# Prompt attentions by pairs of heads, a shorter inverse and 32-row strips for the samples' state, in a two-layer hybrid decode step

### What does this kernel compute?

```python
def token_mixing(h, pos, past, keep, l, P):
    proj = h @ P['w_in'][l]
    ya, shift_new, wkv_new = rwkv7_mixer(pa, past['shift'], past['wkv'], l, P)
...
    yb = dilated_window_attention(qb, k_all, v_all, past['swa_k'].shape[1]).reshape(b_, t_, W_B)
...
    o_lat = latent_attention(q_lat, q_rope, ckv_all, krope_all, past['ckv'].shape[1])
    yc = jnp.einsum('bthc,chv->bthv', o_lat, kv_up[..., DNOPE:]).reshape(b_, t_, W_C)
    gates = jax.nn.sigmoid(pg + P['b_gate'][l]).reshape(b_, t_, N_BRANCH, D_MODEL)
    m = (gates[:, :, 0] * (ya @ P['w_branch_a'][l]) + gates[:, :, 1] * (yb @ P['w_branch_b'][l])
         + gates[:, :, 2] * (yc @ P['w_branch_c'][l]))

# dilated_window_attention, one block of 128 queries, group g
s = jnp.einsum('bqhd,bqjhd->bqhj', qb[:, :, g], kg).astype(jnp.float32) * scale
p = jnp.exp(s - lse[..., None])
outs.append(jnp.einsum('bqhj,bqjhd->bqhd', p, vg.astype(jnp.float32)))

# rwkv7_recurrence, one token
sa = jnp.einsum('bhvk,bhk->bhv', s, -kk_t)
s = (s * w_t[:, :, None, :] + sa[..., None] * (kk_t * a_t)[:, :, None, :] + v_t[..., None] * k_t[:, :, None, :])
```

### What was edited?

- `prompt`: 8 steps of two heads instead of 16 of one. The three score matmuls of a head of branch B alternate with those of the head on the other 64 partitions; the value matmuls alternate between the two 64-column halves of the output. Both heads' softmaxes are transposed into one bank. The matmuls dealt between are 9 a pair (branch B) and 11 a pair (branch C) instead of 5 and 6 a head; the rest comes around the last pair.
- The copies of the transposed softmax and of the values out of PSUM go from VectorE to ScalarE, one for both heads.
- RWKV: the half of the inverse that is not transposed is no longer computed in the last step of each chunk.
- `sample_states`: one 64-row matmul over 512 columns (all 8 samples) becomes two 32-row matmuls over 256 columns (4 samples each), four strips of rows in all; the masked operands are half as wide.

```diff
@@ blocks, levels (TensorE)
-                each(lambda R, m: mm(ps[R, 2, col(m, 128)], Q[R, m, 1], X4[R, m]))
+                if g < 4:
+                    each(lambda R, m: mm(ps[R, 2, col(m, 128)], Q[R, m, 1], X4[R, m]))
...
-                    each(lambda R, m: mm(ps[R, bank, col(m, 128)], W[R, m, 1], Gs[R, m]))
+                    if i < 2:
+                        each(lambda R, m: mm(ps[R, bank, col(m, 128)], W[R, m, 1], Gs[R, m]))
@@ sample_states (TensorE)
-                    for R in (slice(0, 64), slice(64, 128)):
-                        mm(ps[R, m, :], VB[0][R, 4 + m], ue[R], True, False)
-                    for R in (slice(0, 64), slice(64, 128)):
-                        q = mm(ps[R, m, :], KDr[0][R, m], ve[R], False, True)
+                    strips = [(ps[32 * i - 32 * (i % 2):32 * i - 32 * (i % 2) + 64, 2 * (m % 2) + i % 2, 256 * (m // 2):256 * (m // 2) + 256],
+                               slice(32 * i, 32 * i + 32)) for i in range(4)]
+                    for out, four in strips:
+                        mm(out, VB[0][four, 4 + m], ue[four], True, False)
+                    for out, four in strips:
+                        q = mm(out, KDr[0][four, m], ve[four], False, True)
@@ sample_states (VectorE)
-                        q = dve.tensor_tensor(UV[:, m % 2, x], a.unsqueeze(1).to_broadcast([P, NB, DH]), bm, ALU.mult)
+                        q = dve.tensor_tensor(UV[:, m % 2, x], a.unsqueeze(1).to_broadcast([P, 4, DH]), bm, ALU.mult)
@@ prompt (TensorE)
+                def values(q):
+                    t, m = q // 4, q % 4
+                    pe.wait_ge(S["prompt_pt"], base + q + 1)
...
+                    for i in range(t + 1):
+                        for r in range(2):
+                            hd = 2 * m + r
+                            last = mm(ps[64 * r:64 * r + 64, 5, P * (q % 2):P * (q % 2) + P], rows[:, i, hd * 64:hd * 64 + 64], PTp[r][:, i, :], i == 0, i == t)
...
+                for q in range(8):
+                    if q:
+                        pe.wait_ge(S["prompt_s"], 2 * (base + q))
+                    scores(q // 4, q % 4)
+                    deal(DEAL_PAIR[tag][0], cap)
+                    if q:
+                        values(q - 1)
+                    deal(DEAL_PAIR[tag][1], cap)
+                    turns(q)
@@ scores of branch B (TensorE)
-                    for g in range(3):
-                        col = (n % 2) * 1024 + g * 256
-                        o = ps[:, col // 512, col % 512:col % 512 + (t + 1) * P]
-                        q = mm(o, qT[r0:r0 + 64, 4 * g + hd // 2, t * P:t * P + P], kT[r0:r0 + 64, hd // 2, 0:(t + 1) * P])
+                    for g in range(3):
+                        for r in range(2):
+                            R, at = slice(64 * r, 64 * r + 64), 1024 * r + 256 * g
+                            q = mm(ps[:, at // 512, at % 512:at % 512 + (t + 1) * P], qT[R, 4 * g + m, t * P:t * P + P], kT[R, m, 0:(t + 1) * P])
@@ prompt (ScalarE, new)
+                for q in range(8):
+                    gates_out(complete(dealt_in_pairs(tag, q, 0), "gate"))
+                    for r in range(2):
+                        act.wait_ge(S["prompt_nm"], 2 * (base + q) + r + 1)
+                        shares = scores(r, (q // 4 + 1) * P)
+                        act.activation(shares, shares, ACT.Exp, scale=scale, bias=sml[:, 2 + r:3 + r], accum_out=sml[:, 4 + r:5 + r]).then_inc(S["prompt_e"], 1)
...
+                    gates_out(complete(dealt_in_pairs(tag, q, 1), "gate"))
+                    if q:
+                        finish(q - 1)
+                    act.wait_ge(S["prompt_T"], base + q + 1)
+                    n = q // 4 + 1
+                    act.activation(PTpair[:, :, 0:n, :], ps[:, 4, :].rearrange("p (r i k) -> p r i k", r=2, i=2)[:, :, 0:n, :], ACT.Copy).then_inc(S["prompt_pt"], 1)
```

More of the change, by code:

```diff
@@ L90, in constants @@
     both = lambda a: np.concatenate([a, a]) * 1.0
-    put("bmask", both(t[:, None] // TS == np.arange(NB)[None, :]))
+    put("bmask", both(t[:, None] // TS % 4 == np.arange(4)[None, :]))
     put("ist", (np.arange(P)[:, None] % 64 == t[None, :]) * 1.0)
@@ L157 @@
 LAST_BANK = 6
-FFN0, DOWN0, PROMPT0 = {"f1": 0, "f2": KF}, {"f1": 0, "mix": KD + 2, "f2": 2 * KD + 6}, {"swp": 0, "mlp": 2 * H}
+FFN0, DOWN0, PROMPT0 = {"f1": 0, "f2": KF}, {"f1": 0, "mix": KD + 2, "f2": 2 * KD + 6}, {"swp": 0, "mlp": H}
 NSLOT = 3
-DEAL_ROWS, DEAL_QK, DEAL_SW, DEAL_LAT, DEAL_UNIT, DEAL_ROPE, DEAL_HEAD, DEAL_ML = 1, 16, 5, 6, 3, 16, 2, 6
+DEAL_ROWS, DEAL_QK, DEAL_LAT, DEAL_UNIT, DEAL_ROPE, DEAL_HEAD = 1, 16, 6, 3, 16, 2
+DEAL_PAIR = {"swp": (5, 4), "mlp": (6, 5)}
 HEAD = 3
@@ L195, with dealt_in_pairs @@
 N_DEAL = 2 * (64 + 32) + 64
-DEAL_AT = {"sw": DEAL_QK, "lat": 96}
+DEAL_AT = {"swp": DEAL_QK, "lat": 96}
 DEAL_AT["units"] = DEAL_AT["lat"] + DEAL_LAT
 DEAL_AT["heads"] = DEAL_AT["units"] + 6 * DEAL_UNIT + DEAL_ROPE
-DEAL_AT["ml"] = DEAL_AT["heads"] + 8 * DEAL_HEAD + 2
+DEAL_AT["mlp"] = DEAL_AT["heads"] + 8 * DEAL_HEAD + 2
+def dealt_in_pairs(tag, q, part):
+    return DEAL_AT[tag] + sum(DEAL_PAIR[tag]) * q + sum(DEAL_PAIR[tag][:part])
 def complete(steps, kind):
@@ L356, in build @@
         Gs, X4, RHS, U, RH = [cut(big, 5632 + 256 * i, 4, CHUNK) for i in range(5)]
-        UV = big[:, 3840:5888].rearrange("p (i x b v) -> p i x b v", i=2, x=2, b=NB)
+        UV = big[:, 3840:4864].rearrange("p (i x b v) -> p i x b v", i=2, x=2, b=4)
         VB = [cut(ring, 8192 + 512 * i, 8, CHUNK) for i in range(2)]
@@ L373, in build @@
         PTp = [cut(ring, 10392 + 256 * i, 2, P) for i in range(2)]
+        PTpair = ring[:, 10392:10904].rearrange("p (r i k) -> p r i k", r=2, i=2)
         vrow = cut(ring, 10904, 2, W_A)
@@ L681, in _ @@
                     elif b in (2, 3):
-                        pool.wait_ge(S["prompt_y"], 2 * H + 16)
+                        pool.wait_ge(S["prompt_y"], 2 * H)
                         pool.wait_ge(S["ml_prep"], 1)
@@ L1143, in bc_proj @@
                         deal(DEAL_QK // 8)
[L1145 to L1170, removed]
@@ new lines, in prompt, with turns @@
+            def prompt(tag, scores, rows, cap):
+                base = PROMPT0[tag]
+                def values(q):
+                    t, m = q // 4, q % 4
+                    pe.wait_ge(S["prompt_pt"], base + q + 1)
+                    if q >= 2:
+                        pe.wait_ge(S["prompt_y"], base + q - 1)
+                    for i in range(t + 1):
+                        for r in range(2):
+                            hd = 2 * m + r
+                            last = mm(ps[64 * r:64 * r + 64, 5, P * (q % 2):P * (q % 2) + P], rows[:, i, hd * 64:hd * 64 + 64], PTp[r][:, i, :], i == 0, i == t)
+                    last.then_inc(S["prompt_o"], 1)
+                def turns(q):
+                    for r in range(2):
+                        pe.wait_ge(S["prompt_p"], 2 * (base + q) + r + 1)
+                        for i in range(q // 4 + 1):
+                            last = tr(ps[:, 4, 256 * r + i * P:256 * r + i * P + P], Pc[r][:, i * P:i * P + P])
+                    last.then_inc(S["prompt_T"], 1)
+                for q in range(8):
[7 more added lines that the diff above has]
+                    turns(q)
+                left = cap - begun[0]
+                deal(left // 2, cap)
+                values(7)
+                deal(left, cap)
@@ L1174, in sw_prompt, with scores @@
                 pe.wait_ge(S["roots"], ROOTS["y"])
[L1176 to L1180, removed]
-                    for g in range(3):
-                        col = (n % 2) * 1024 + g * 256
-                        o = ps[:, col // 512, col % 512:col % 512 + (t + 1) * P]
-                        q = mm(o, qT[r0:r0 + 64, 4 * g + hd // 2, t * P:t * P + P], kT[r0:r0 + 64, hd // 2, 0:(t + 1) * P])
-                    q.then_inc(S["prompt_mm"], 1)
-                prompt(0, scores, PBv, DEAL_SW, DEAL_AT["lat"])
+                def scores(t, m):
+                    for g in range(3):
+                        for r in range(2):
+                            R, at = slice(64 * r, 64 * r + 64), 1024 * r + 256 * g
+                            q = mm(ps[:, at // 512, at % 512:at % 512 + (t + 1) * P], qT[R, 4 * g + m, t * P:t * P + P], kT[R, m, 0:(t + 1) * P])
+                            if g == 2:
+                                q.then_inc(S["prompt_mm"], 1)
+                prompt("swp", scores, PBv, DEAL_AT["lat"])
             def sw_sample():
-                pe.wait_ge(S["prompt_y"], 16)
+                pe.wait_ge(S["prompt_y"], H)
                 pe.wait_ge(S["br_ev"], KD)
@@ L1367, in ml_prompt, with scores @@
                 pe.wait_ge(S["ql_ev"], 1)
[L1369 to L1372, removed]
+                def scores(t, m):
                     w = (t + 1) * P
-                    mm(ps[:, n % 2, 0:w], qcT[0:96, hd, t * P:t * P + P], kfull[0:96, hd, 0:w]).then_inc(S["prompt_mm"], 1)
-                prompt(2 * H, scores, vrow, DEAL_ML, N_DEAL)
```

(108 more changed lines are left out.)

4 lines of the change are left out of this document (2 added, 2 removed).

### What does the profiler show before the change?

One profiled execution on the slowest core, in us unless ns is written; L12 is line 12 of the kernel. 1 busy time (PEld: TensorE's weight loads), 2 busy tenths in 40 slices (PEclk: granted clock), 3 DMA queues, 4 the chain that ended last, 5 costly groups with the idle time before them and its releaser, 6 DMA issues.

```text
span 2646.9 us, 53321 instructions
## 1 busy us (share of the span) xinstructions
PE 2569.3 (97%) x23204; PEld 2076.2 (78%) x23204; DVE 1363.5 (52%) x2975; ACT 535.4 (20%) x1185; POOL 67.3 (3%) x92
## 2 busy tenths in 40 slices
PE   7999999999999999999999999999999999999998
PEld 6999856656666667999999997566566666689998
DVE  4663553446452472656376545533455435727654
ACT  2110231122432121311021112311324211221010
POOL 0000000000000110000000000000000001100000
PEclk9999999999999999999999999999999999999999
DMA  6445678631972369443554456685429614794443
GB/s 227 146 113 142 226 253 320 224 115 57 373 307 91 120 254 375 140 150 103 143 160 128 120 168 244 231 309 192 157 93 378 251 65 163 283 340 149 135 110 86
DMA packets 260552, 505.69 MB, mean 191 GB/s; under 512 B 9760, under 2 KB 198560, under 8 KB 245216
## 3 DMA queue, kind: packets, MB, share of 16 engines
q1 hardware_dynamic: 251616, 330.83, 38.0%
q0 software_dynamic: 8704, 171.45, 17.6%
HBM read 491.95 MB, written 140.85 MB: 239 GB/s over the span
## 4 chain that ended last, share of the span: by engine, by line
PE 90%; DVE 4%; ACT 2%; DMA 1%; issue 1%; PEld 0%; SPq 0%; DVEq 0%
PE ps L709 84%; PE ps L712 6%; DMA ring<-in_f_wu_dram 1%; DMA big<-in_cache_swa_k_dram 1%; ACT big L1804 1%; PEld ps L709 0%; DVE reg L1976 0%; ACT reg L1804 0%; DVE x L1968 0%; DVE reg L2257 0%; SPq L573 0%; DVE big L2391 0%; DVE reg L2556 0%; ACT reg L1696 0%; ACT big L1697 0%
## 5 line engine op out<-in xcount | busy, mean ns | idle before, releaser
L709 PE MATMUL ps<-reg 128*128 128x160 f32 (+12 forms) x4584 | 537.1, 293 | 4.2 <-DVE sml L2460 1.8
L709 PEld LDWEIGHTS ps<-reg 128*128 128x128 f32 (+5 forms) x4584 | 469.9, 163 | 52.4 <-issue 36.2
L709 PE MATMUL ps<-h,ring 128*128 128x320 f32 (+2 forms) x1984 | 455.8, 379 | 19.6 <-DMA ring<-in_f_wu_dram 13.8
L709 PE MATMUL ps<-reg,ring 128*128 128x160 f32 (+1 forms) x3040 | 458.9, 306 | 0.0
L709 PEld LDWEIGHTS ps<-reg,ring 128*128 128x128 f32 x3040 | 426.3, 189 | 16.6 <-issue 6.4
L709 PEld LDWEIGHTS ps<-h,ring 128*128 128x128 f32 (+1 forms) x1984 | 322.7, 190 | 104.7 <-issue 28.0
L709 PE MATMUL ps<-ring,h 128*128 128x512 f32 (+3 forms) x896 | 246.4, 468 | 0.0
L709 PEld LDWEIGHTS ps<-big,ring 128*128 128x128 f32 (+1 forms) x2112 | 202.7, 166 | 37.1 <-issue 27.1
L709 PE MATMUL ps<-big,ring 128*128 128x160 f32 (+2 forms) x2112 | 227.5, 278 | 3.7 <-DVE big L2391 3.2
L709 PEld LDWEIGHTS ps<-ring,h 128*128 128x128 f32 (+1 forms) x896 | 103.1, 163 | 79.6 <-issue 63.7
L709 PE MATMUL ps<-big,reg 32*64 32x256 f32 (+8 forms) x2144 | 131.9, 345 | 0.0
(11 more groups left out here) (321 smaller groups left out, 2694.9 us busy)
## 6 DMA issues: line engine op xcount, KB each, us to landing
out_o_swa_k_s_dram<-in_cache_swa_k_dram POOLq DMA_DIRECT2D x16, 4080.0 KB, 15.5
out_o_swa_v_s_dram<-in_cache_swa_v_dram POOLq DMA_DIRECT2D x16, 4080.0 KB, 16.8
ring<-in_w_in_dram SPq DMA_DIRECT2D x30, 2048.0 KB, 9.1
ring<-in_f_wd_dram SPq DMA_DIRECT2D x32, 1408.0 KB, 7.1
ring<-in_f_wg_dram SPq DMA_DIRECT2D x42, 1024.0 KB, 5.5
ring<-in_f_wu_dram SPq DMA_DIRECT2D x42, 1024.0 KB, 8.1
big<-in_cache_swa_k_dram SPq DMA_DIRECT2D x32, 1024.0 KB, 8.5
ring<-in_cache_swa_v_dram SPq DMA_DIRECT2D x32, 1024.0 KB, 7.0
```

The source lines that it names most:

```text
L709: return pe.matmul(out, lhsT, rhs, start=first, stop=last, skip_group_check=True)
```

### How fast was the old version?

| what | value |
|---|---|
| median of three runs | 2647.28 us (2644.46 to 2647.95) |
| profiled execution | 2648.68 us, span 2646.9 us |
| TensorE busy | 2569.3 us, 97% of the span |
| VectorE busy / ScalarE busy | 1363.5 us (52%) / 535.4 us (20%) |
| share of TensorE in the chain that ended last | 90% |
| mean granted TensorE clock | 0.991 |
| branch B prompt, 128 keys: mask and maximum of one head (VectorE) | 0.56 us, the negated maximum 0.15 us |
| the same: reciprocal, two additions, scaling | 0.16 us and three times 0.29 us |
| wait of TensorE for the state's masked operands, first layer | 1.01 us and 0.60 us |

### What was expected?

TensorE, busy 97% of the span, was taken to bound the kernel where the change acts. Savings of 17 (scores), 12 (values), 7 (inverse halves), 5 (samples' state) and 4 (first waits), together 45 us, less 3 given back, gave 2605 us (2592 to 2624).

### Faster or slower?

Change in run time: -1.2%.

The changed kernel takes 2615.75 us (median of 8 runs, 2607.44 to 2635.25) against 2647.98 us (10 runs): ratio 0.9877, 95% interval 0.9852 to 0.9902, 32 us less. The profiled execution took 2612.63 us with a span of 2610.8 us, 36.1 us less than before.

What follows compares the result with a forecast made beforehand.

Steps and rivals of the forecast that it cites:

- the scores: Branch B's prompt scores: alternating two heads on the array's row halves saves nearly half, 8.5 us a layer, 17 in all.
- the values: Value matmuls of the prompt attentions, 39 us in four stages: alternating column halves takes some 30% off, 12 us.
- The milder rival: Branch B's prompt: the 64-row scores share all 128 columns and stay serial, 2622 us; no chance of its own given.
- The harsh one: Prompt pairs: softmax, exponential and switches outlast dealt matmuls by 2 us in 32 pairs, no overlap: 2670 us; slower 0.02.
- The first waits: Start of branch B's prompt: waits should go, as first gates are taken out ahead of the exponentials, 4 us.
- the step that failed: Prompt pairs: both softmaxes stand between scores and transposes; with ScalarE's added copies, 3 us are given back.
- the omitted inverse halves: RWKV recurrence: 80 unread records a layer at 0.045 us go, 3.6 us a layer, 7 in all.
- The samples' state: RWKV samples' state: four strips at once and masked operands half as wide save 2.5 us a layer, 5 in all.

### Why was the prediction right, and where its terms were off?

The forecast was 2605 us (2592 to 2624) with a sum of 45 us saved and 3 given back; measured were 2615.75 us, 32 saved. Direction and range held, the sum did not: the scores came out as forecast, the values a little above, but one cost stood in another place and was four times as large, and the recurrence grew where it was to shrink. That the time still fell near the forecast is in part luck, as gains that nobody forecast cover some of this.

**The main cause, two matmuls at once on the halves of the array.** Most of the gain is overlap on TensorE in the prompt attentions: the same matmuls, two at a time. With two full-array matmuls moved to between the two heads' scores, and nothing else changed, branch B's stage grew by 10.8 us in each layer, 9.4 of them in the scores themselves, and the kernel from 2602.7 to 2619.6 us; with one such matmul moved to between the two heads' values the kernel took 2616.7 us. (Both are measured on a version in which one wait, told of below, had been taken away.) This agrees with the Trainium skill, TensorEngine Tiling (Array Packing), Key Properties: different tiles can load weights and multiply in parallel. The forecast gave the scores 17 us and the values 12. The pace of the score records halved, from 0.258 to 0.131 us with 256 keys and from 0.156 to 0.079 with 128. Over the whole stage, waits taken off, the scores went from 18.4 to 9.5 us a layer, 17.8 us in both. The values were taken to cost 39 us and to lose 30%. Both were off, in opposite directions: the 39 came from the pace of short groups, and from each group's start to that of the next they took 30 us; and a pair takes the 0.36 us (128 keys) or 0.58 us (256) that one head took before, so half goes: 3.8 us in each of four stages, 15 us. The milder rival, that scores that share all 128 columns stay serial, is refuted by the same numbers. The harsh one, at 2670 us, had 32 pairs waiting 2 us each and no overlap; neither came. Its price was too low besides: 64 us on top of 2605 make it without taking the overlap away.

**The first waits.** Forecast to go, 4 us for both layers. They were 2.4 us a layer (0.60 for VectorE, 1.83 for ScalarE's gate) and only 0.2 is left. In the first layer of before, TensorE's granted clock also fell to half for 3.41 us from 587.6 us on, right behind these waits, and this went with them; it is the difference between 81.36 and 79.67 us of branch B's stage in the two layers.

**What comes back in branch B: the step that failed.** The forecast looked for the cost at the transposes, where the softmax of a pair has to be ready, and put 3 us on it. There was none there. The wait came in the dealt matmuls: these change from 8-deep gate products to 4-deep branch products within the stage, so tiles are finished twice as often, and the two PSUM banks are free only once VectorE has taken them out. VectorE's fixed order puts that behind both heads' reciprocals, additions and scalings, 3 us. TensorE waited 1.86, 2.59 and 0.73 us in each layer, 10.4 us in all (the last of them had been 0.46 before, for another copy of VectorE, so 9.4 are new), and the granted clock fell to half near the end of three of the four long waits. When the tiles were taken out ahead of the reciprocals, the two long waits went, 0.55 us came back at a transpose and the 0.73 stayed; the stage went from 69.7 and 71.15 to 64.2 us and the kernel to 2602.7 us. So the wait is not one for VectorE's throughput (it is 50% busy) but for a place in its order. The forecast had 3 us for this stage's new cost; taking the tiles out earlier brought back 12.4 in the two layers.

**The recurrence.** Forecast: 7 us for the omitted inverse halves, from 80 records a layer at 0.045 us. In the timeline an omitted row of 16 records was worth 0.47 us, not 0.72, as its neighbours overlap it: 4.7 us in all. But the recurrence as a whole became longer, 266.5 us in both layers against 261.2. TensorE pauses in it with no engine to wait for: 2.9 and 5.0 us, where it had been 0.2 and 0. Its busy time, the cost of half-clock stretches taken off, fell by only 2.3 us. With the RWKV part of the change alone, all of the kernel gained 4 us with an interval that reaches zero, though the matmuls saved are worth 4.7 and the samples' state 5.5. In the changed kernel all six pauses over half a microsecond end 1.2 to 1.5 us after a 16 KB block of the instruction queue has landed: the one of 2.50 us that ends at 1779.49 us follows a block that landed at 1778.04. In the changed kernel, timeline of TensorE:

```profile
1775.73 1.15 PE L716 MATMUL ps<-big 64*64 64x64 f32 x32
1776.71 0.28 PE L716 MATMUL ps<-big,ring 64*64 64x64 f32 x2
1779.49 0.68 PE L716 MATMUL ps<-big,ring 64*64 64x64 f32 x14 [2.50 <-issue]
```

Two of sixteen records of one row run, and fourteen come 2.5 us later. When eight cache copies were moved away from the recurrence, its DMA share fell from 0.65 to 0.15 and all pauses went. That late instruction blocks cause the pauses, and that the copies make them late, fits both and rests on these two observations; it is not shown. The copies alone do not do it: the kernel before has them too, at a DMA share of 0.64 to 0.66, and had 0.2 and 0 us of pauses. In six traces of the shortened recurrence beside the copies, two layers each, the pauses came to 1.3 to 5.0 us every time. So they go with the change, though the old recurrence stands in one trace only; what in the change brings them stays open. The Trainium skill, Runtime: NRT & Kernel Launch, section Instruction fetch mechanics, says that each engine refills its instruction memory in 16 KiB blocks by a DMA queue of its own and that the cost is mostly hidden. The block size agrees with the trace's 16 KB; if the pauses are that cost, up to 5.0 us of 135 were not hidden here.

**The samples' state.** Forecast 2.5 us a layer, measured 2.73 (9.05 to 6.32). The four strips overlap (16 records in about 1.0 us against 8 of double length in 1.9), and the rest is waiting for VectorE, 2.3 us of 6.3. This term was right.

**Branch C's prompt.** Its scores fill 96 of the array's 128 rows and were not laid on halves; it fell by 5.0 us a layer, of which the values explain 3.7. From each group's start to that of the next, the grouped transposes took 2.6 us where 3.5 had been and the scores, two heads to a group, 5.3 where 6.2 had been; a new wait of 0.46 us for a branch tile stands against that. No experiment takes the grouping alone away.

**The sum.** In the traces a stage's length is TensorE's busy time as it would be at full clock, its idle time, and what half-clock stretches cost (half of the busy time in them). Changes in us, both layers together:

| stage | busy at full clock | idle | half clock | length |
|---|---|---|---|---|
| branch B prompt | -28.4 | +5.0 | +3.2 | -20.2 |
| branch C prompt | -10.3 | +0.4 | 0.0 | -10.0 |
| samples' state | -6.8 | +1.3 | 0.0 | -5.5 |
| recurrence | -2.3 | +7.6 | 0.0 | +5.3 |
| everything else | +1.9 | -0.9 | -6.8 | -5.8 |

In branch B the scores and values make 25.4 of the 28.4 us of busy time; its idle time is 9.4 us for the tiles less 4.4 of first waits. The last row was in no forecast. It holds one pause of 3.88 us of the kernel before, at 990.9 us, where the changed one has 1.03, and above all half-clock stretches. Each kernel has one trace, so how much of the 5.8 us belongs to the change is not known. By the medians of the runs 32 us were saved, by the two traces 36.1.

### What carries over to other kernels?

When matmuls fill half of the array's rows or columns, put two independent ones on the two halves next to each other, and look at busy time over count, not at the mean of one record, to see whether they run at once. When full-array and half-array matmuls take turns, keep each kind together: one more group cost 0.20 us here. When work is regrouped, follow every small consumer in an engine's fixed order, not only the heavy chain: here the eviction of two PSUM banks stood behind 3 us of softmax and cost 12 us. In a stage of very small matmuls look for waits that no engine ends: here removing matmuls beside large copies gave back less than their time, possibly because their instructions arrived late.

### What was not expected of the hardware?

- Matmuls on the other half of the rows started ahead of matmuls that stand before them in the program. With three matmuls (six records) of one head and then three of the other, the second head's stream began at 592.894 us while three records of the first were still to start (593.000, 593.111 and 593.223), and twelve records took 1.19 us instead of twice 0.86. The Trainium skill, TensorE: Matmul & The Clock Gate, section The mechanism, says that matmuls start and end strictly in program order; in the starts that this trace gives they did not, and the measurement decides.
- TensorE's granted clock fell to half for 3.41 us near the end of waits of 1.9 to 2.6 us inside a stage that was otherwise busy, though not of each of them: the wait of 2.59 us in the first layer had no such stretch, that of 2.60 in the second had. It also fell with no wait at all: with the copies moved away, TensorE had been busy without a pause from 500 us on, and at 528.4 us its clock fell to half for 6.83 us.
- With the DMA engines at 0.15 instead of 0.65 of their time, TensorE had no pause in 130.6 us of the shortened recurrence, in both layers; with 0.65 it had 1.3 to 5.0 us. The longer recurrence of before had 0.2 and 0 us at 0.64 and 0.66.
